# RMS norms of a decoder trunk: sums with tokens on partitions, root and reciprocal of 128x4, and a spread by TensorE

**Profile.** One profiled execution on the slowest core, in us unless ns is written; L12 is line 12 of the kernel. 1 busy time (PEld: TensorE's weight loads), 2 busy tenths in 40 slices (PEclk: granted clock), 3 DMA queues, 4 the chain that ended last, 5 costly groups with the idle time before them and its releaser, 6 DMA issues.

```text
span 2234.5 us, 29828 instructions
## 1 busy us (share of the span) xinstructions
PE 2124.5 (95%) x11082; PEld 1749.4 (78%) x11083; DVE 803.7 (36%) x1531; ACT 669.2 (30%) x1111; POOL 551.2 (25%) x257
## 2 busy tenths in 40 slices
PE   6999799999999999999997999989999999999978
PEld 4866477877888888767664788759999999999956
DVE  6664531255220225674555212661110111011145
ACT  4444443333331332443353443340000000000033
POOL 1422123443444444333211244320000000000012
PEclk9999899999999999999999999988999999999989
DMA  4321113322332332222211233338999899989722
GB/s 110 85 54 49 38 50 87 99 85 85 94 111 81 99 104 85 74 69 76 57 45 38 57 94 94 89 106 226 249 238 267 238 246 238 272 233 245 201 88 66
DMA packets 513139, 275.07 MB, mean 123 GB/s; under 512 B 22294, under 2 KB 505110, under 8 KB 513058
## 3 DMA queue, kind: packets, MB, share of 16 engines
q1 hardware_dynamic: 508770, 259.30, 43.0%
q0 software_dynamic: 4288, 14.71, 2.1%
HBM read 264.51 MB, written 9.44 MB: 123 GB/s over the span
## 4 chain that ended last, share of the span: by engine, by line
PE 85%; DVE 8%; ACT 3%; issue 2%; DMA 1%; POOL 1%; DVEq 0%; ACTq 0%; SPq 0%; POOLq 0%
PE ps L1236 26%; PE ps L853 17%; PE ps L855 16%; PE ps L854 16%; PE ps L912 3%; PE ps L937 2%; PE ps L924 2%; DVE rstd L1975 1%; PE ps L890 1%; DVE tmp L2292 1%; DVE tmp L2468 1%; DVE tmp L1991 1%; DVE tmp L2289 1%; DMA x_tok<-in_x_dram 1%; PE ps L1003 0%
## 5 line engine op out<-in xcount | busy, mean ns | idle before, releaser
L745 POOL TENSOR_TENSOR w_lo<-w_raw,w_hi 128x1024 fp32r<-128x1024 f32 (+3 forms) x206 | 506.0, 2456 | 1001.3 <-ACT w_hi L1474 1001.3
L853 PE MATMUL ps<-h_hi,w_hi 128*128 128x512 f32 x1200 | 491.7, 410 | 18.0 <-DVE h_lo L1985 10.5
L855 PE MATMUL ps<-h_hi,w_lo 128*128 128x512 f32 x1200 | 470.2, 392 | 0.0
L854 PE MATMUL ps<-h_lo,w_hi 128*128 128x512 f32 x1200 | 469.3, 391 | 0.0
L1474 ACT ACTIVATE w_hi<-w_raw 128x1024 fp32r<-128x1024 f32 (+1 forms) x206 | 236.9, 1150 | 569.9 <-PE ps L855 569.6
L853 PEld LDWEIGHTS ps<-h_hi,w_hi 128*128 128x128 f32 x1200 | 227.2, 189 | 80.6 <-issue 24.6
L1236 PE MATMUL ps<-hg,ring_a 128*128 128x160 f32 x2048 | 287.2, 301 | 0.6 <-ACT hg L1788 0.6
L1236 PEld LDWEIGHTS ps<-hg,ring_a 128*128 128x128 f32 x2048 | 282.6, 191 | 0.8 <-ACT hg L1788 0.7
L855 PEld LDWEIGHTS ps<-h_hi,w_lo 128*128 128x128 f32 x1200 | 226.1, 188 | 48.6
L854 PEld LDWEIGHTS ps<-h_lo,w_hi 128*128 128x128 f32 x1200 | 226.8, 189 | 47.3 <-issue 6.0
L2370 DVE TENSOR_TENSOR ga<-silu,ps 128x160 f32<-128x160 f32 x88 | 28.3, 321 | 356.0 <-PE ps L1236 356.0
(11 more groups left out here) (321 smaller groups left out, 2791.2 us busy)
## 6 DMA issues: line engine op xcount, KB each, us to landing
w_raw<-in_w_in_dram SPq DMA_DIRECT2D x92, 512.0 KB, 3.8
ring_a<-in_w_exp_gate_dram SPq DMA_DIRECT2D x64, 512.0 KB, 4.9
ring_a<-in_w_exp_up_dram SPq DMA_DIRECT2D x64, 512.0 KB, 4.8
ring_b<-in_w_exp_down_dram SPq DMA_DIRECT2D x32, 704.0 KB, 6.4
ring_a<-in_w_exp_down_dram SPq DMA_DIRECT2D x32, 704.0 KB, 8.0
ring_b<-in_w_exp_gate_dram SPq DMA_DIRECT2D x24, 512.0 KB, 5.7
ring_b<-in_w_exp_up_dram SPq DMA_DIRECT2D x24, 512.0 KB, 5.5
w_raw<-in_w_ffn_gate_dram SPq DMA_DIRECT2D x22, 512.0 KB, 3.8
```

The lines of the kernel that those rows point to most:

```text
L745: nc.gpsimd.tensor_tensor(lo[:, 0:n * width], w_raw[:, raw, 0:n * width], hi[:, 0:n * width].bitcast(F32), ALU.subtract).then_inc(lo_done, ...
L853: nc.tensor.matmul(dst, wh, hi[:, k, :], start=(first and i == 0), stop=False)
L854: nc.tensor.matmul(dst, wh, lo[:, k, :], start=False, stop=False)
L855: matmul = nc.tensor.matmul(dst, wl, hi[:, k, :], start=False, stop=(last and i == n - 1))
```

**Old kernel.**

| | before |
|---|---|
| median of the timed runs | 2233.13 us |
| the profiled execution, own time / span | 2236.29 us / 2234.5 us |
| mean granted TensorE clock | 0.981 |
| TensorE busy | 2124.5 us (95%) |
| VectorE / ScalarE / GpSimd busy | 803.7 / 669.2 / 551.2 us |
| chain that ended last | PE 85%, DVE 8%, ACT 3%, issue 2%, DMA 1%, POOL 1% |
| in that chain, `DVE rstd L1975` | 1% |
| reciprocals of 128x512 | 10 at L1975 and 1 at L2482, 3352 to 3354 ns each |

**Computes.**

```python
def rmsnorm(x, gain):
    xf = x.astype(jnp.float32)
    y = xf * lax.rsqrt(jnp.mean(xf * xf, axis=-1, keepdims=True) + NORM_EPS)
    return (y * gain.astype(jnp.float32)).astype(x.dtype)

for i in range(DEPTH):
    h = rmsnorm(x, mix_norm[i])
    proj = h @ w_in[i]
    ...
    q_c = to_heads(rmsnorm(cq, mla_q_norm[i]) @ w_uq[i], MLA_HEADS)      # cq: 512 x 256
    kv_c = to_heads(rmsnorm(ckv, mla_kv_norm[i]) @ w_ukv[i], MLA_HEADS)  # ckv: 512 x 256
    ...
    x = x + merged @ w_out[i]
    h = rmsnorm(x, ffn_norm[i])
    x = x + swiglu(...)  # or the experts
    g = jax.nn.sigmoid(rmsnorm(x, ple_norm[i]) @ w_ple_gate[i])
    x = x + g * (p[i] @ w_ple_proj[i])
return rmsnorm(x, final_norm)
```

**Patch.** The ones become the moving operand, one column wide, and the squares the stationary one, so that a token's sum lands on that token's partition: 128x4 for 512 tokens. Root and reciprocal are taken of 128x4 (`roots`). TensorE then multiplies each column, repeated over 128 columns by a stride of zero, with the identity, which puts the inverse root of every token back on all partitions of the bank. Full norms read it from PSUM; latent norms have ScalarE copy it to `rstd`. The dummy matmuls are cut and moved, and ScalarE's order at the gate norm of layer 0 changes.

```diff
+            def token_sums(bank, src, start, stop):
+                for b in range(TB):
+                    last = nc.tensor.matmul(ps[:, bank, b:b + 1], src[:, b * P:(b + 1) * P], ones[:, 0:1],
+                                            start=(start and b == 0), stop=(stop and b == TB - 1), skip_group_check=True)
+                return last
 def norm_total():
     pe.wait_ge(sum_ready, t.sum_ready.next(KC - 1))
-    nc.tensor.matmul(ps[:, 7, :], ones, rstd[:], start=True, stop=False)
+    token_sums(7, rstd, start=True, stop=False)
     pe.wait_ge(sq_ready, t.sq_ready.next(KC))
-    nc.tensor.matmul(ps[:, 7, :], ones, sq[:, 1, :], start=False, stop=True).then_inc(norm_mm, t.norm_mm.inc())
+    token_sums(7, sq[:, 1, :], start=False, stop=True).then_inc(norm_mm, t.norm_mm.inc())
+            def spread_root(bank):
+                pe.wait_ge(inv_ready, t.inv_ready.next())
+                for b in range(TB):
+                    last = nc.tensor.matmul(ps[:, bank, b * P:(b + 1) * P], roots[:, b:b + 1].to_broadcast([P, P]), ident, start=True, stop=True)
+                last.then_inc(rstd_ready, t.rstd_ready.inc())
...
 # latent_step, TensorE (norm_sums uses token_sums too)
                         elif u >= 4:
-                            pe.wait_ge(root_ready, t.root_ready.next())
+                            t.root_ready.add()
+                            pe.wait_ge(rstd_kept, t.rstd_kept.next())
...
+                    if i in (30, 38):
+                        spread_root(3 if i == 30 else 7)
...
 # mixer norm
                 norm_total()
-                keep_busy(7 if l else 4, 1)
+                keep_busy(1, 1)
+                spread_root(7)
+                keep_busy(2, 1)
 # feed-forward norm, after the transposes of p
-                keep_busy(4, 2)
+                spread_root(7)
+                keep_busy(2, 2)
 # total_squares after the experts
-  matmul(ps[:, 7, b * P:(b + 1) * P], ones, (sq, tmp)[b % 2][:, k // 4, k % 4 * P:(k % 4 + 1) * P], ...)
+  matmul(ps[:, 7, b:b + 1], (sq, tmp)[b % 2][:, k // 4, k % 4 * P:(k % 4 + 1) * P], ones[:, 0:1], ...)
 # gate norm, layer 0
                     norm_total()
+                    keep_busy(1, 1)
+                    spread_root(7)
                     pe.wait_ge(plo_ready, t.plo_ready.now())
                     embed(0), embed(1)
                     ...
-                    keep_busy(2, 1)
 # gate norm, layer 1
-                    keep_busy(8, 6)
+                    keep_busy(1, 6)
+                    spread_root(7)
+                    keep_busy(3, 6)
 # final norm
             norm_total()
+            spread_root(7)
...
 # ScalarE
-                A(rstd[:], ps[:, bank, :], ACT.Sqrt, bias=..., scale=1.0 / dim).then_inc(root_ready, ...)
+                A(roots[:], ps[:, bank, 0:TB], ACT.Sqrt, bias=..., scale=1.0 / dim).then_inc(root_ready, ...)
+            def keep_root(bank):
+                act.wait_ge(rstd_ready, t.rstd_ready.now())
+                A(rstd[:], ps[:, bank, :], ACT.Copy).then_inc(rstd_kept, t.rstd_kept.inc())
...
 # ScalarE, gate norm of layer 0
                     split_hi()
+                    norm_hi(range(3), h_hi)
                     act.wait_ge(unit_done, t.unit_done.next())
-                    for k in range(2):
-                        norm_hi((k,), h_hi)
-                        next_embedded(1)
-                    norm_hi((2,), h_hi)
+                    next_embedded(2)
+                    norm_hi((3,), h_hi)
                     next_embedded(2)
                     split_hi()
+                    norm_hi((4, 5), h_hi)
                     act.wait_ge(unit_done, t.unit_done.next())
...
 # VectorE
 def inverse_root():
     dve.wait_ge(root_ready, t.root_ready.next())
-    V.reciprocal(rstd[:], rstd[:]).then_inc(dve_step, t.dve_step.inc())
-    dve.wait_ge(dve_step, t.dve_step.now())
+    V.reciprocal(roots[:], roots[:]).then_inc(inv_ready, t.inv_ready.inc())
+    t.rstd_ready.add()
...
+                    dve.wait_ge(rstd_ready, t.rstd_ready.now())
+                factor = rstd[:] if latent else ps[:, 7, :]
...
+                if i in (29, 37):
+                    inverse_root()
```

More of the change, by code:

```diff
@@ L266, in __init__ @@
         self.gate_kept = Tally(s["gate_kept"])
+        self.inv_ready = Tally(s["inv_ready"], 0)
+        self.rstd_ready = Tally(s["rstd_ready"], 0)
+        self.rstd_kept = Tally(s["rstd_kept"], 0)
 @contextmanager
@@ L300, in build_trunk @@
         at0, at1, at2, at3 = slab("slab0", 65536), slab("slab1", 16384), slab("slab2", 17408), slab("slab3", 8192)
+        assert at3 + 8192 + 4 * TB <= nc.sbuf_base
         const = sb("const", [P, K_COLS])
@@ L375, in build_trunk @@
         pp = at("pp", [P, KC, T], F32, at0)
+        roots = at("roots", [P, TB], F32, at3 + 8192)
         cos_d, sin_d = at("cos_d", [P, T], F32, at3), at("sin_d", [P, T], F32, at3 + 2048)
@@ L533, in build_trunk @@
         gate_kept = sem("gate_kept")
+        inv_ready = sem("inv_ready")
+        rstd_ready = sem("rstd_ready")
+        rstd_kept = sem("rstd_kept")
         sems = dict(
+            inv_ready=inv_ready, rstd_ready=rstd_ready, rstd_kept=rstd_kept,
             w_landed0=w_landed0, w_landed1=w_landed1, setup_landed=setup_landed, table_landed=table_landed, x_landed=x_landed,
@@ L895, in norm_sums @@
                     pe.wait_ge(sq_ready, t.sq_ready.next())
-                    nc.tensor.matmul(ps[:, bank, :], ones, sq[:, k % 2, :], start=(k == 0), stop=(k == chunks - 1)).then_inc(norm_mm, t.norm_mm.inc())
+                    token_sums(bank, sq[:, k % 2, :], start=(k == 0), stop=(k == chunks - 1)).then_inc(norm_mm, t.norm_mm.inc())
             def turn(dst_bank, src):
@@ L1294, in total_squares @@
                     for k in range(KC):
-                        last = nc.tensor.matmul(ps[:, 7, b * P:(b + 1) * P], ones, (sq, tmp)[b % 2][:, k // 4, k % 4 * P:(k % 4 + 1) * P],
+                        last = nc.tensor.matmul(ps[:, 7, b:b + 1], (sq, tmp)[b % 2][:, k // 4, k % 4 * P:(k % 4 + 1) * P], ones[:, 0:1],
                                                 start=(k == 0), stop=(k == KC - 1))
@@ L1489, in root @@
                 act.wait_ge(norm_mm, t.norm_mm.now())
-                A(rstd[:], ps[:, bank, :], ACT.Sqrt, bias=const[:, K_EPS:K_EPS + 1], scale=1.0 / dim).then_inc(root_ready, t.root_ready.inc())
+                A(roots[:], ps[:, bank, 0:TB], ACT.Sqrt, bias=const[:, K_EPS:K_EPS + 1], scale=1.0 / dim).then_inc(root_ready, t.root_ready.inc())
+                t.rstd_ready.add()
+            def keep_root(bank):
+                act.wait_ge(rstd_ready, t.rstd_ready.now())
+                A(rstd[:], ps[:, bank, :], ACT.Copy).then_inc(rstd_kept, t.rstd_kept.inc())
             def angle_tables(n, cos_t, sin_t):
@@ L1587, in latent_step @@
                         A(sq[:, k, :], ckv_raw[:, k, :], ACT.Square).then_inc(sq_ready, t.sq_ready.inc())
+                if i == 30:
+                    keep_root(3)
                 if i == 33:
@@ L1592, in latent_step @@
                     root(7, RANK)
+                if i == 38:
+                    keep_root(7)
                 if i == 39:
@@ L1873, in _ @@
                     split_hi()
+                    norm_hi(range(3), h_hi)
                     act.wait_ge(unit_done, t.unit_done.next())
-                    for k in range(2):
-                        norm_hi((k,), h_hi)
-                        next_embedded(1)
-                    norm_hi((2,), h_hi)
+                    next_embedded(2)
+                    norm_hi((3,), h_hi)
                     next_embedded(2)
                     split_hi()
+                    norm_hi((4, 5), h_hi)
                     act.wait_ge(unit_done, t.unit_done.next())
-                    for k in range(3, KC):
-                        next_embedded(1) if k < KC - 1 else None
-                        norm_hi((k,), h_hi)
+                    next_embedded(2)
+                    norm_hi((6,), h_hi)
+                    next_embedded(2)
+                    norm_hi((7,), h_hi)
                     assert embedded_at[0] == KC
@@ L1974, in inverse_root, with norm @@
                 dve.wait_ge(root_ready, t.root_ready.next())
-                V.reciprocal(rstd[:], rstd[:]).then_inc(dve_step, t.dve_step.inc())
-                dve.wait_ge(dve_step, t.dve_step.now())
-            def norm(src, chunks, gain, hi, lo, inverted=False, full=None):
-                if not inverted:
+                V.reciprocal(roots[:], roots[:]).then_inc(inv_ready, t.inv_ready.inc())
+                t.rstd_ready.add()
+            def norm(src, chunks, gain, hi, lo, latent=False, full=None):
+                if latent:
+                    dve.wait_ge(rstd_kept, t.rstd_kept.next())
+                else:
                     inverse_root()
+                    dve.wait_ge(rstd_ready, t.rstd_ready.now())
+                factor = rstd[:] if latent else ps[:, 7, :]
                 def lower(k):
@@ L1991, in norm @@
```

(13 more changed lines are left out.)

**Predicted.** TensorE (95% busy) was taken as the bound, waiting for a serial chain at full-width norms; 9.6 + 1.5 + 1.5 - 1 - 4 = 7.6 us saved gave 2225.5 us, between 2218 and 2233.

**Outcome.** Run time stayed within half a per cent, down by 0.44%.

The changed kernel took 2225.23 us (median of ten runs, 2222.56 to 2229.65) against 2233.26 us of the kernel before in the same sessions (2231.51 to 2237.95). The ratio is 0.9956, with a 95% interval of 0.9948 to 0.9964: 9.8 us faster, between 8.0 and 11.6; the two medians alone are 8.0 us apart, at the edge of that. The forecast was 2225.5 us and a saving of 7.6. The profiled execution took 2223.68 us, its span is 2221.8 us.

What follows compares the result with a forecast made beforehand.

Steps and rivals of the forecast that it cites:

- the full norms: Seven full-width norms, where a shorter serial chain was forecast to save 11.6 us together.
- the four latent norms: Norms among filler products with TensorE busy, reciprocals hidden; each gains a 1.0 us spread: a loss of 4 us.
- The spread's price: The added leg of four f32 matmuls, eight records, on TensorE: about 1.0 us, plus two handovers of about 0.15 us.
- The feared wait of TensorE at the latent spreads: TensorE stands there for ScalarE and VectorE, busy in a head's softmax, by 3 us at each of four.
- their reciprocals hidden: At the four latent norms TensorE is busy with filler products, so the old reciprocals cost nothing and shortening them saves nothing.
- The chain of an exposed full norm: After the norm's sum, a fully exposed norm goes from 4.1 to 1.7 us: 2.4 us saved.
- the unlikely case: TensorE waits at latent spreads and lower activity costs clock after exposed norms: about 2237 us; slower had chance 0.09.
- the mixer norm of layer 1: One of four exposed full-width norms forecast to save 2.4 us each.
- The gate norm of layer 0: Under embedding products, reciprocal hidden, next products wait for a split; spread and its wait push work back: 1 us lost.
- The gate norm after the experts: TensorE's clock is slow at first, but surplus busy-keeping matmuls go: 1.5 us saved.
- The feed-forward norm of layer 0: In the first layer, the norm meets a GpSimd split that holds up VectorE: 1.5 us saved.
- The other exposed full norms: Both mixer norms, the second layer's feed-forward norm and the final norm: 2.4 us saved each, 9.6 us.

**Why the forecast time came true, and its parts did not.**

The main cause of the gain is not the full norms' shorter chain but the four latent norms. With the change at the latent norms alone the kernel took 0.9969 of the time before, 6.9 us less (interval 4.0 to 9.8), of the 9.8 us in all; with the change at the seven full norms alone it took 1.0000 of it (2.9 us slower to 2.7 us faster). The forecast had it the other way: 11.6 us saved by the full norms in sum, and 4 us lost at the latent ones, together 7.6 us. The sum was near by luck: two errors of about 11 us cancelled.

The full norms came to nothing mostly because one of them gave back what the others gained. With only the gate norm of layer 0 put back into its old form the kernel took 0.9911 of the time before, 19.9 us less, which is 13.0 us more than the latent norms alone gave (give or take some 5), for 12.6 us that the forecast had for these six. In the traces of the five kernels that have the new form at all six, these stretches added 4 to 10 us to the lead.

**The latent norms: missed, and in sign.** The forecast took their reciprocals for hidden, because TensorE was busy beside one of them, and charged each with a 1.0 us spread. But VectorE's 3.35 us stood ahead of work that the attention needed. ScalarE had 7.67 us of idle time before it could round the second latent norm's chunk, its copy for the attention stood behind that in program order, and TensorE waited 4.98 us for the copy. With the change TensorE's wait was gone. Putting one unused reciprocal of 3.35 us back into each latent norm, and leaving all else, cost 8.9 us (0.9996 of the time before against 0.9956), so it is the length of the reciprocal on VectorE, and not the place of the root, that had been paid. The spread's price was right: with the change at the latent norms alone, the spreads of layer 0 cost 1.1 and 1.2 us of lead each, where 1.0 us was forecast. (The lead is how much earlier the same product starts than in the kernel before.) The feared wait of TensorE at the latent spreads, 3 us at each, did not come: at the first of layer 0 TensorE came to the spread 3 us after the reciprocal was done. The step that failed is "their reciprocals hidden": the forecast looked at the first latent norm of a layer and took the second for its like; TensorE's wait for ScalarE's copy was not followed back.

**The chain of an exposed full norm: right at the high clock.** The forecast said 4.1 us to 1.7 us from the root to the first scaled chunk. The traces show 4.18 us before and 1.83 us after at the feed-forward norm of layer 0: 2.35 us. The small reciprocal took 0.18 us, the root 0.26 us, the spread 1.06 us; the token sums took 1.05 us for eight records where the wide ones took 1.12 us.

**What the clock takes: left to the unlikely case, and it happened in part.** At the mixer norm of layer 1 a saving of 2.4 us was expected and 0.2 us came (0.8 to 1.5 us in the other kernels with the narrow form there). Timeline of the changed kernel:

```profile
961.39 2.05 PE L913 MATMUL ps<-const 128*128 128x512 f32 x2
961.62 0.26 ACT L1523 ACTIVATE roots<-ps,const 128x4 f32<-128x4 f32 x1 [1.89 <-PE ps L891]
...
961.99 0.18 DVE L2018 RECIPROCAL roots<-roots 128x4 f32<-128x4 f32 x1 [2.92 <-ACT roots L1523]
...
963.24 1.91 PE L907 MATMUL ps<-const,roots 128*128 128x128 f32 x8
...
965.19 1.41 DVE L2038 SCALAR_TENSOR_TENSOR tmp<-x,gains,ps 128x512 f32<-128x512 f32 x2 [3.02 <-PE ps L907]
```

The granted clock was 0.50 from 961 to 967 us, its lower level, 1.2 GHz. The busy-keeping matmul (2.05 us, where it takes 1.10 us at the higher level) was still running when the reciprocal was done at 962.17, and the spread took 1.91 us for 1.06. So 3.57 us passed from the root to the first scaled chunk, where 1.83 us pass at 2.4 GHz. In the old form the reciprocal took 3352 to 3354 ns at all eleven norms, whatever TensorE's clock; the new one puts TensorE into the chain. The Trainium skill says the same of the levels (TensorE: Matmul & The Clock Gate, "What's actually happening"): the gate grants 1.2 or 2.4 GHz, by how busy the engine has been of late. By that the spread's two durations, 1.06 and 1.91 us, are those of the two levels, and the trace agrees. The low clock there goes with the change: over 955 to 980 us the granted clock was 1.00 in the two profiled kernels with the old form of this norm and 0.86 to 0.93 in all six with the new one. At the gate norm of layer 0 (880 to 925 us) it was 1.00 in the three with the old form and 0.89 to 0.96 in the five with the new one. At the mixer norm of layer 1 the low clock begins, in all six, before the busy-keeping matmul right behind the sums is over, and so ahead of those that the change took out. TensorE waits 2.3 us ahead of the sums in every kernel; behind wide sums the clock stayed high, behind one-column sums it fell. So at this norm the fall goes with the one-column sums; no run puts these sums alone back.

**The gate norm of layer 0: the direction right, the size missed.** A loss of 1 us was forecast; 4.8 us of lead were lost in the changed kernel and 6.6 us in the one with full norms alone. With this one norm put back into its old form the kernel took 0.9911 of the time before, about 10 us less than with the whole change (give or take 4), of which its trace shows 4.8 us at this norm. Under the embedding products nothing waited for the norm, the gate products wait for a weight split, and so the spread (1.05 us) and a busy-keeping matmul ahead of the products only pushed back TensorE's work, and the split behind it: 2.1 us. Another 2.1 us went with a wait for ScalarE to empty a bank. And the change took out the two busy-keeping matmuls ahead of the gate products: TensorE idled for 3.88 us, the granted clock was 0.66 over the next products instead of 1.00, and 1.3 us went there (0.6 us came back in the wait for the split). With ScalarE's old order alone put back, the wait for the bank was gone, but the loss was still 6.0 us, so the trace doesn't show that order as the cause; the time (0.9936, 4.5 us less than the changed kernel, give or take 4) leaves a part of it open.

**The gate norm after the experts: 1.5 us saved was forecast, 1.4 us were lost.** The one-column token sums ran at the low clock, 3.4 to 3.6 us for each of the four groups of 16 records; with 128 columns moving the first group took 3.0 us and the others 2.0 us, as the clock came back. The granted clock over the experts' end was 0.55 instead of 0.77. With that norm and its sums put back the clock there was 0.79, but the time was the same within the measurement (0.9951 against 0.9956), so what the low stretch costs is not shown by times.

**The feed-forward norm of layer 0: right in the changed kernel.** 1.5 us forecast, 1.6 us in its trace (0.1 us with the full norms alone, where a low-clock stretch followed). It was less than 2.35 us because of GpSimd: VectorE's `h_lo` (what the rounding to `h_hi` leaves over) took 2.16 us instead of 0.69 us beside GpSimd's split.

```profile
517.62 2.35 POOL L754 TENSOR_TENSOR x_lo_ffn<-w_raw,x_hi_ffn 128x1024 fp32r<-128x1024 f32 x1 [1.84 <-ACT x_hi_ffn L1507]
...
518.36 2.16 DVE L2032 TENSOR_TENSOR h_lo<-tmp,h_hi 128x512 fp32r<-128x512 f32 x1
```

The Trainium skill (SBUF — State Buffer, "SBUF: two separate sides") calls the port pair that VectorE and GpSimd share an exclusive lock, held for a whole instruction. The trace fits that: `h_lo` ended at 520.52 us, 0.55 us after GpSimd's split had ended.

**The other exposed full norms: near.** The feed-forward norm of layer 1 and the final norm gained 1.8 us each in the changed kernel, for 2.4 us forecast; in the final norm the spread ran at the low clock (2.08 us). What the mixer norm of layer 0 gained can't be read, since the start of the kernel varies by more.

What stays open: the parts (6.9 and 0.0 us) leave 2.9 us to the whole's 9.8, which their intervals cover, and the start of the kernel varied by 5.0 us between two kernels that differ in nothing up to there (a lead of 5.7 and of 0.7 us). Some 5 of the 10 us that the gate norm of layer 0 gave when it was put back are not located. The one-column sums and the busy-keeping matmuls were never changed alone, so what each does to the clock rests on where in the traces it falls.

**What to carry to other kernels.**

Ask of a long instruction on a lightly loaded engine not only whether TensorE is busy beside it, but what stands behind it in its own engine's order and in that of the next: here the four norms whose reciprocals looked hidden gained 6.9 us, and the seven full ones together nothing that can be measured. Where TensorE is given a small job inside a chain of other engines, price it at both clock levels, and put it where TensorE has nothing better to do, or leave the old form there: one norm under other products cost about 10 us (give or take 4), as much as the whole change gained. Where a chain gets shorter and busy-keeping matmuls go with it, look at the granted clock of the stretch behind.

**What the runs showed of the hardware.**

- A 128x512 float32 reciprocal on VectorE took 3.35 us and a 128x4 one 0.18 us; a root on ScalarE 0.69 and 0.26 us.
- Float32 matmuls with 128x128 weights and a single moving column took as long as with 128 columns: eight records 1.05 us, and the eight of a spread 1.06 us. At the low clock 16 records of one column took 3.4 to 3.6 us, and the eight of a spread 1.9 to 2.1 us.
- Where one-column matmuls replaced 128-column ones at the end of the experts, the granted clock over some 38 us was 0.55 instead of 0.77; all five kernels that had them show one low-clock stretch of 34 to 38 us there, and the three without them two, of 10 and 7 us.
- At the mixer norm of layer 1, behind the same wait of 2.3 us, the granted clock stayed at 1.00 with wide sums (two kernels) and fell with one-column sums (six kernels, 0.86 to 0.93 over 25 us).
- The kernel before varied between 2231.3 and 2239.97 us over all sessions, so a difference of less than about 4 us needed the ratio of many runs.
